# GpSimd's state products in two blocks of quarters, a later wait for the states, and another order of the first loads

**Trace summary.** One profiled execution on the slowest core, in us unless ns is written; L12 is line 12 of the kernel. 1 busy time (PEld: TensorE's weight loads), 2 busy tenths in 40 slices (PEclk: granted clock), 3 DMA queues, 4 the chain that ended last, 5 costly groups with the idle time before them and its releaser, 6 DMA issues.

```text
span 1772.3 us, 25830 instructions
## 1 busy us (share of the span) xinstructions
PE 1636.3 (92%) x9098; PEld 1322.8 (75%) x9098; DVE 760.0 (43%) x1408; ACT 328.1 (19%) x852; POOL 212.4 (12%) x259
## 2 busy tenths in 40 slices
PE   5999999999877899999979999999988779999998
PEld 3888885767755678888868888766776557788887
DVE  3444212766547644442134441137664666344411
ACT  1000001434544300000000000023345442000000
POOL 2000000231412300000000000003313322000000
PEclk9999999999989899999989999999999889999999
DMA  6877562311534349785468765332217133787652
GB/s 234 284 258 250 135 179 96 118 54 55 180 87 129 124 148 307 244 274 138 135 200 275 238 219 151 119 129 91 72 52 244 55 102 103 236 281 241 207 151 70
DMA packets 234651, 295.18 MB, mean 167 GB/s; under 512 B 10201, under 2 KB 215177, under 8 KB 230825
## 3 DMA queue, kind: packets, MB, share of 16 engines
q1 hardware_dynamic: 225928, 197.93, 36.9%
q0 software_dynamic: 8608, 95.79, 15.6%
HBM read 287.43 MB, written 73.33 MB: 204 GB/s over the span
## 4 chain that ended last, share of the span: by engine, by line
PE 76%; issue 10%; DVE 4%; POOL 3%; ACT 2%; DVEq 2%; POOLq 2%; ACTq 0%; DMA 0%
PE bank L1767 36%; PE bank L1784 18%; PE bank L1807 7%; PE bank L2189 3%; PE bank L2136 2%; PE bank L1813 2%; PE bank L1736 2%; POOLq L631 2%; PE bank L1961 1%; PE bank L1803 1%; PE bank L2023 1%; POOL ring L472 0%; PE bank L1810 0%; PE bank L1911 0%; POOL ring L468 0%
## 5 line engine op out<-in xcount | busy, mean ns | idle before, releaser
L1767 PE MATMUL bank<-h_T,ring 128*128 128x264 f32 x2816 | 636.0, 390 | 15.6 <-DVE h_T L1096 15.6
L1767 PEld LDWEIGHTS bank<-h_T,ring 128*128 128x128 f32 x2816 | 540.5, 192 | 111.4 <-DVE h_T L1096 17.6
L1784 PE MATMUL bank<-act_T,ring 128*128 128x264 f32 x1408 | 313.9, 386 | 0.0
L1784 PEld LDWEIGHTS bank<-act_T,ring 128*128 128x128 f32 x1408 | 267.5, 190 | 45.8
L1103 DVE TENSOR_SCALAR sg<-sg 128x264 f32<-128x264 f32 x88 | 26.2, 298 | 350.0 <-ACT sg L705 350.0
L1105 DVE RECIPROCAL sg<-sg 128x264 f32<-128x264 f32 x88 | 158.7, 1803 | 6.4
L1807 PE MATMUL bank<-ring,h_T 128*128 128x256 f32 (+2 forms) x512 | 155.4, 458 | 3.2 <-DVE h_T L1096 3.2
L2136 PE MATMUL bank<-wuk,TM 128*128 128x288 f32 x512 | 150.2, 440 | 0.0
L705 ACT ACTIVATE sg<-bank 128x264 f32<-128x264 f32 x88 | 34.4, 391 | 614.9 <-PE bank L1767 614.9
L1807 PEld LDWEIGHTS bank<-ring,h_T 128*128 128x128 f32 x512 | 97.1, 194 | 51.5 <-issue 38.4
L1116 DVE SCALAR_TENSOR_TENSOR x_T<-bank,x_T 128x264 f32<-128x264 f32 x32 | 13.8, 433 | 259.3 <-PE bank L1784 259.3
(11 more groups left out here) (412 smaller groups left out, 1449.7 us busy)
## 6 DMA issues: line engine op xcount, KB each, us to landing
ring<-in_w_gate SPq DMA_DIRECT2D x44, 1024.0 KB, 7.4
ring<-in_w_up SPq DMA_DIRECT2D x44, 1024.0 KB, 9.7
ring<-in_w_down SPq DMA_DIRECT2D x64, 704.0 KB, 6.3
out_s_swa_k<-in_cache_swa_k POOLq DMA_DIRECT2D x16, 2047.0 KB, 9.7
out_s_swa_v<-in_cache_swa_v POOLq DMA_DIRECT2D x16, 2047.0 KB, 15.1
ring<-in_w_in SPq DMA_DIRECT2D x16, 1024.0 KB, 6.6
ring<-in_w_in SPq DMA_DIRECT2D x16, 512.0 KB, 4.4
ring<-in_w_out SPq DMA_DIRECT2D x8, 1024.0 KB, 7.6
```

Of the source, the lines that this page charges most:

```text
L1767: last = pe.matmul(bank(2 * q + g, P, NT), w[:, g, c, q * P:(q + 1) * P], h_T[:, c, :], start=(c == 0), stop=(c == KC - 1))
L1784: last = pe.matmul(bank(4 + m % 2, P, NT), w[:, c, :], act_T[:, c, :], start=(c == 0), stop=(c == FT - 1))
```

**Starting point.**

| what | value |
|---|---|
| median of three runs | 1773.7 us |
| profiled execution, its own time | 1773.86 us |
| its span | 1772.3 us |
| PE busy | 1636.3 us, 92% |
| DVE busy | 760.0 us, 43% |
| ACT busy | 328.1 us, 19% |
| POOL busy | 212.4 us, 12% |
| mean granted TensorE clock | 0.969 of full speed |

**Task.**

```
x += 1/2 * SwiGLU_1(RMSNorm(x))
x += W_out [ A | B | C | D ]( RMSNorm(x) @ W_in )
x += 1/2 * SwiGLU_2(RMSNorm(x))
```

```
# A, one sample: scores over all cached rows, softmax, weighted sum of the latent rows
s = (qn . kn + qr . kr) * MLA_SCALE ;  p = softmax(s) ;  ctx = sum_k p[k] * lat[k]
# C: mLSTM, one step            # D: HGRN2, one step
C1 = dec * C + wend * k (x) v    S1 = exp(lf) * S + kin (x) v
h  = (q . C1) / max(|q.n1|, e)   o  = q . S1
```

**Modification.** Four things are moved or cut.

1. SP loads only x and the identity before the weights. ACT's queue, which issued no loads before, issues the three small tables, the eight reads of the page table and the rest of the constants, behind its table load and ahead of its first copy. PE's start waits for x and the identity alone; it waits for the constants at the first projection.
2. On DVE the squares of x stand ahead of the row numbers and the gate bounds; on ACT the exponential for the bounds stands behind the eight copies. POOL writes the iota ahead of the large memset of `TM`.
3. POOL's D products (decay and products) stand together behind the all-reduce of sample 2, and the C products together behind that of sample 4. The four D operations over 128 x 2048 elements are cut into quarters of 128 x 512.
4. DVE awaits and spreads the states behind the sums of sample 2 in place of sample 1.

```diff
+QUARTERS = [slice(8 * j, 8 * j + 8) for j in range(4)]
@@ sync
-            for j in range(RUNS):
-                sp.dma_start(pidx[j * PAGES:(j + 1) * PAGES, DEPTH, :], t["page_table"].rearrange("o (b g) -> g (o b)", b=DEC),
-                             allow_slow_non_contiguous=True).then_inc(sem("constants_loaded"), 16)
-            for dst, name in ((cst, "constants"), (gcols, "g_col"), (lbx, "lb_col"), (cbias, "c_bias")):
-                sp.dma_start(dst[:], t[name]).then_inc(sem("constants_loaded"), 16)
+            sp.dma_start(ident, t["constants"][:, K_ID:K_ID + P]).then_inc(sem("x_loaded"), 16)
@@ gpsimd
+            pool.iota(psub[:, :], [[0, 1]], base=0, channel_multiplier=1).then_inc(sem("iota_done"), 1)
             pool.memset(TM[:, :, :], 0.0).then_inc(sem("ones_set"), 1)
             pool.memset(qrb[:, :, :, :], 0.0).then_inc(sem("ones_set"), 1)
-            pool.iota(psub[:, :], [[0, 1]], base=0, channel_multiplier=1).then_inc(sem("iota_done"), 1)
...
                 pool.wait_ge(sem("state_m"), l + 1)
-                pool.tensor_tensor(OUTER, rep(kd, 2, HD), rep(SI[:, X_DI:X_DI + HD], 1, 32), MUL)
-                pool.tensor_tensor(STD, STD, rep(fd, 2, HD), MUL)
+                for r in QUARTERS:
+                    pool.tensor_tensor(OUTER[:, r], rep(kd[:, r], 2, HD), rep(SI[:, X_DI:X_DI + HD], 1, 8), MUL)
+                    pool.tensor_tensor(STD[:, r], STD[:, r], rep(fd[:, r], 2, HD), MUL)
             def state_d_products(l):
                 pool.drain()
-                pool.tensor_tensor(STD, STD, OUTER, ADD)
+                for r in QUARTERS:
+                    pool.tensor_tensor(STD[:, r], STD[:, r], OUTER[:, r], ADD)
                 pool.drain()
-                pool.tensor_tensor(OUTER, STD, rep(qd, 2, HD), MUL).then_inc(sem("state_d_products"), 1)
+                for r in QUARTERS:
+                    last = pool.tensor_tensor(OUTER[:, r], STD[:, r], rep(qd[:, r], 2, HD), MUL)
+                last.then_inc(sem("state_d_products"), 1)
...
-                    if b == 1:
+                    if b == 2:
                         state_d_decay(l)
-                    if b == 2:
                         state_d_products(l)
-                    if b == 3:
+                    if b == 4:
                         state_c_decay(l)
-                    if b == 4:
                         state_c_products(l)
@@ scalar
             act.preload_act_table_set("natural_log_exp_and_others")
-            act.wait_ge(sem("ones_set"), 4)
-            act.wait_ge(sem("lb_shifted"), 1)
-            act.activation(lbs[:, :, 0:H], lbs[:, :, H:2 * H], ACT.Exp).then_inc(sem("lb_exp"), 1)
+            for dst, name in ((gcols, "g_col"), (lbx, "lb_col"), (cbias, "c_bias")):
+                act.dma_start(dst[:], t[name]).then_inc(sem("constants_loaded"), 16)
+            for j in range(RUNS):
+                act.dma_start(pidx[j * PAGES:(j + 1) * PAGES, DEPTH, :], t["page_table"].rearrange("o (b g) -> g (o b)", b=DEC),
+                               allow_slow_non_contiguous=True).then_inc(sem("constants_loaded"), 16)
+            act.dma_start(cst[:, P:], t["constants"][:, P:]).then_inc(sem("constants_loaded"), 16)
+            act.wait_ge(sem("ones_set"), 2)
             for c in range(KC):
                 act.wait_ge(sem("x_turned"), c + 1)
                 act.copy(x_T[:, c, :], bank(c, P, NT)).then_inc(sem("x_copied"), 1)
+            act.wait_ge(sem("lb_shifted"), 1)
+            act.activation(lbs[:, :, 0:H], lbs[:, :, H:2 * H], ACT.Exp).then_inc(sem("lb_exp"), 1)
@@ tensor
-            pe.wait_ge(sem("constants_loaded"), (RUNS + 4) * 16)
-            pe.wait_ge(sem("x_loaded"), 3 * 16)
+            pe.wait_ge(sem("x_loaded"), 4 * 16)
...
-            pe.wait_ge(sem("ones_set"), 4)
+            pe.wait_ge(sem("ones_set"), 2)
...
                 norm(l, 1)
+                pe.wait_ge(sem("ones_set"), 4)
+                pe.wait_ge(sem("constants_loaded"), (RUNS + 4) * 16)
                 pe.wait_ge(sem("small_loaded"), (l + 1) * 3 * 16)
```

More of the change, by code:

```diff
@@ L1051, in _ @@
             dve.memset(sst[:, :], 0.0).then_inc(sem("stream_out"), OUT_CREDIT)
+            for c in range(KC):
+                dve.wait_ge(sem("x_copied"), c + 1)
+                dve.drain()
+                last = dve.tensor_tensor(sqx[:, :], x_T[:, c, :], x_T[:, c, :], MUL)
+                dve.drain()
+                if c < KC - 1:
+                    some = dve.tensor_tensor(ssum[:, :], ssum[:, :], sqx[:, :], ADD)
+                if c == KC - 2:
+                    some.then_inc(sem("squares_ready"), 1)
+            last.then_inc(sem("squares_ready"), 1)
             dve.wait_ge(sem("iota_done"), 1)
@@ L1080, in _ @@
                 dve.tensor_scalar(lbs[:, i, H:2 * H], lbt[:, 0, :], -1.0, 1.0, MUL, ADD)
[L1082 to L1091, removed]
             def norm(l, k):
```

**After the run.** Run time went down by 1.7%.

| | us |
|---|---|
| forecast | 1750 (1737 to 1767) |
| changed kernel, median of 4 | 1743.2 (1741.4 to 1746.3) |
| kernel before, 4 runs beside them | 1776.2 (1773.6 to 1780.7) |
| ratio | 0.983, interval 0.980 to 0.985 |
| profiled execution: time, span | 1746.3, 1744.7 (before 1773.9, 1772.3) |

A forecast was written before the change was run, and what follows sets the result against it. PE was taken to hold 76% of the chain, standing still at the start and in the samples, where DVE sets the pace. 1773.86 less 8.4 (start) and 15.5 (samples) gave 1750 us, range 1737 to 1767.

The forecast's parts named there:

- The start: Up to the first SwiGLU matmul: it comes at 22.0 in place of 30.36, 8.4 us earlier.
- the weights move beside them; I add 0.6: Start, constants' landing: 0.6 us added for weight loads moving beside them, from 16.8 to 17.4.
- One sign of being wrong: Start: a wait at DVE's preparation beyond 18 us would show the forecast wrong.
- Rival A: Start: constants arrive late beside the weights, landing at 33.9 by its bound; 1766.5 us in all; chance 0.14.
- The memset: Start: the memset of TM (6.90 us) beside the squares costs nothing; if it blocks them, the gain is 1.5.
- it gives nothing: Samples, first layer: moving the 10.58 us wait for the states gains nothing, since DVE then awaits sample 0's all-reduce.
- The D block: Samples: work of 19.3 us on POOL between changes of kind; DVE shifts sample 3 at 560.5, against 557.37 before.
- The new wait: Samples: DVE arrives near 558 and waits for the all-reduce of sample 3, 1 to 4 us.
- The C block: Samples: POOL's decay and products end at 581.2; 4.5 us charged for held DVE operations; last shift at 593.5.
- The sum: Samples: maximum of sample 2 to last shift 67.0 us; gains 5.7 and 9.8 in the layers, 15.5 together.
- C: Samples: blocks are only moved, DVE pays in blocking what it saved in waiting; start alone remains, 1765.5; chance 0.16.
- B: Samples: POOL's back-to-back quarters keep DVE out, its operation waits 13.5 us; 1777 in all, slower; chance 0.08.

The follow-up runs named there:

- k1: The kernel before with the new start alone, samples as before: median 1767.0 us, ratio to before 0.996.
- k3: The changed kernel with the four D operations uncut (128x2048) in the same two blocks: median 1749.2 us, ratio to before 0.985.
- k7: The changed kernel with a semaphore of its own for the large load of constants: median 1742.0 us, ratio to before 0.983.
- k9: k7 with GpSimd's memset of TM ahead of the iota again: median 1743.4 us, ratio to before 0.983.
- k12: The changed kernel with the D operations in halves (128x1024) in place of quarters: median 1742.7 us, ratio to before 0.982.
- k0: The changed kernel run again without any edit, as the yardstick: median 1744.7 us, ratio to before 0.982.
- k4: The changed kernel with four blocks behind samples 1 to 4, D still in quarters, state wait behind sample 1: median 1771.4 us, ratio to before 0.998.
- k8: The changed kernel with SP's weight loads held until all constants have landed: 1747.1 us in one run.
- k5: The changed kernel with the state wait and its small operations back behind sample 1: median 1747.2 us, ratio to before 0.984.
- k2: The kernel before with the samples' part alone, start as before: median 1751.7 us, ratio to before 0.987.

**Why the prediction was right, point by point.**

**The start: right way, 1.5 us too much.** Forecast 8.4, measured 6.9. ACT's twelve issues were to end at 7.8; they ended at 9.23, since the page table's eight took 5.98 and not 3.65, and the first copy came 0.1 behind them at 9.33, as it did in seven other kernels (k1, k3, k7, k9 to k12). PE, which began at 7.96, was no longer what held it: where PE was the last (k0, k4, k8) the copy came 1.0 behind PE's start, which would be 8.95. With the weights held (k8) PE began at 6.88 and the copy came at 7.87, so the weights delay both. The squares ended at 17.36 in place of 16. The constants were the later path, as forecast, at 19.30 and not 17.4. The term that was mis-sized is "the weights move beside them; I add 0.6": it is 3.8 (k8). ACT's queue issuing at 1.03, beside the table load and not behind it, took some of that back (the page table's issues began at 2.55 and not 3.7; k8's 15.50 is 1.3 ahead of the forecast's 16.8 without weights), and what stands behind took 4.2 in place of 4.6. One sign of being wrong thus came true: DVE's preparation waited beyond 18, until 19.30. Rival A thus came true by 1.9 of the 16.5 us between 17.4 and its bound of 33.9.
The Trainium skill (DMA: Bandwidth & Descriptors, Queues, rings and completion order) says that an engine takes a whole packet from one queue before it turns to the next. By that the single elements would wait behind runs of weight rows; k8 agrees in direction, and its 3.8 is less than a quarter of the 17.1 by which the bound had the constants later. No run here shows the turns themselves.

**The memset: right for the squares, and I left out another case.** The squares kept 0.43. But the preparation's TENSOR_SCALAR was held until the memset ended (k7 1.51, k9 0.23). The Trainium skill (SBUF — State Buffer, Who interferes with whom) says both: a DVE instruction with two SBUF inputs meets a GpSimd instruction that reads SBUF, not one that only writes, while copy and tensor_scalar can enter a mode that uses both of DVE's port pairs, one of which it shares with GpSimd. The rows agree with both (0.43 beside the memset; 1.51 against 0.23); which mode DVE was in no trace shows. In the changed kernel it cost nothing, because the constants came later still.

**The state wait: "it gives nothing": right.** DVE waits for the all-reduce in its place (10.96 until 501.09), and k5 shows no difference.

**The D block: right within 1.1.** From the maximum of sample 2 (518.72) to the shift of sample 3: 32.9, forecast 34.0. The change of kind took 7.78 (7.54), the work 17.9 (19.3), the way back 6.6 (6.55). The error is mainly in the 1.7 given to DVE's turns. Quarters of a multiplication followed each other at 1.00, four in 4.03 to 4.04 with no turn between (k4's L503 in layer 1), against 3.62 uncut: 0.14 a start, so the twelve cost 1.7 where I gave 1.9. L500's four took 4.97, and the addition takes 4.50 uncut too, so that is starts. Only L503's 4.57 leaves room for a turn, 0.5 in all. Between the quarters of L493 and L494 POOL lost nothing, though DVE's operations got in there. The new wait was 1.74, inside the 1 to 4.

**The C block: the sum of the terms was too high by 1.7.** From the shift of sample 3 to the last: 14.8 + 16.5 = 31.3, forecast 33.0. The first of the two was 1.6 longer than a sample's 13.2, the second 3.3 shorter than its 19.8. The holds were 3.3 (1.13, 0.89 and 1.85, less their usual 0.55) where I charged 4.5; and what is held is not all lost. The 13.2 were taken from the kernel before, from 557.4 to 570.5, where DVE waited for ACT:

```profile
DVE decs L1470 <- ACT TM L999: 1.6, 3, 1.0
```

(us in total, times, longest). DVE's waits now, in layer 1 from 551.6 to 566.3:

```profile
DVE decs L1475 <- ACT TM L1004: 3.2, 4, 1.3
```

and from 566.5 to 582.8, behind the holds:

```profile
DVE decs L1475 <- ACT TM L1004: 0.2, 1, 0.2
```

While DVE stood, ACT got ahead, and most of the wait for it was gone. I had added the holds to a sample's 13.2 us that contained 1.6 of such waits. In the sample before it they were 3.2, 1.6 more, and that is the first difference.

**The sum.** Maximum of sample 2 to the last shift: 64.1 measured, 67.0 forecast, 72.7 before; layer 2 65.8 against 76.8. That is 8.6 and 11.0 where I had 5.7 and 9.8; counted over all eight all-reduces the samples gave 20.6, where I had 15.5. +5.1 there and -1.5 at the start is the 3.6 by which the profiled execution (27.5) beat the sum (23.9). That the two errors have opposite signs is luck; the sum is nearer than its parts. The rest of the distance to 1743.2 is the spread between executions: the profiled one was the slowest of four.

**The rivals.** C fell with k1 and k2. B fell too: DVE got its turn between quarters, and none of its operations beside the D block of layer 1 was held by more than 1.1 us. Its mechanism is real, though, and k3 shows its price where operations are uncut: 3 to 5 us in two layers, not the 27 between B's time and the forecast, since even POOL's long operations gave DVE a turn between them.

**What to carry to other kernels.**

Where a shared engine stands still at every change between two kinds of instruction, count its changes, not its busy time: going from eight to four a layer, and with it the blocks to other samples, gave over 17 us (k1 to k3), while the cut alone gave nothing (k4). Cutting a long GpSimd operation can pay where the other engine would otherwise be held and nothing else makes it wait (here 3 to 5 us in the traces); try it together with the move that takes the waits away. Loads issued on a computing engine's queue take that engine's time: ACT's first copy waited for its twelfth issue. An early load is worth what the latest of its rivals for the same point leaves: here three roots (constants, memset, iota) ended within 0.3 us of each other, and removing one showed the next.

**What the runs showed of the hardware.**

- The iota, POOL's first instruction of its kind, came 8.3 us behind the instruction ahead of it in the kernel before and in k2, 8.97 behind in k8 (weights held), and 9.35 to 11.67 in the eleven others, the changed kernel (9.35) among them. It was shortest where few weights moved; that it loads something by the same DMA engines would fit, and wasn't tested.
- Eight issues of the same small transfer took 3.7 us with no weight loads beside them (the kernel before, k8) and 5.1 to 6.3 beside them.
- A memset of GpSimd held a DVE TENSOR_SCALAR on 128x8 integers for 1.3 us (k7) and left both a TENSOR_TENSOR on 128x264 numbers (0.43) and a TENSOR_SCALAR on 128x1 (0.15) alone.
- In the changed kernel POOL stood still for 6.14 to 7.97 us at each of the eight changes, four a layer, between the all-reduce and a product, in either direction, with nothing that the profile shows to wait for.
